# Attention's sweep for the row maximum: two heads at once, each on its own half of the array's rows

## The diff under test

One matmul of the sweep now takes one head against 512 keys with only 64 rows: the first part of the query, without the rest. An even head uses rows 0 to 63 (`q_parts`) and writes bank 0 of `mx`. An odd head uses rows 64 to 127, from a new tile `q_high` that ScalarE fills with one more copy for each unit, and writes bank 1. A piece is thus two heads times 512 keys, where it was one head times 1024. The maximum gives two values a piece instead of one, and `row_max` has 4 columns a head instead of 2. The maximum is now that of scores with rounded queries; the same shift still applies to every key of a row.

```diff
+        q_high = sb("q_high", [P, 2, H // 2, P], F32R)
...
-        peak = sb("row_max", [P, 2, GROUP, 2])
+        peak = sb("row_max", [P, 2, GROUP, C])
...
                     out = sweep_place(x % room)
-                    h, half = un.g * GROUP + x // 2, x % 2
-                    for c in range(2):
-                        ins = pe.matmul(out[:, c, :], q_parts[:, un.j, h, :], k_first[:, un.g, (2 * half + c) * 512:(2 * half + c + 1) * 512], start=True, stop=True)
+
+                    h, keys = un.g * GROUP + x // C * 2, slice(x % C * 512, (x % C + 1) * 512)
+                    pe.matmul(out[:, 0, :], q_parts[0:HALF, un.j, h, :], k_first[0:HALF, un.g, keys], start=True, stop=True)
+                    ins = pe.matmul(out[:, 1, :], q_high[HALF:P, un.j, h // 2, :], k_first[HALF:P, un.g, keys], start=True, stop=True)
                     ins.then_inc(swept.sem, 1)
...
                 def top_of(un, x, room=1):
                     dve.wait_ge(*swept.now(un.u, x + 1))
-                    dve.tensor_reduce(peak[:, un.g, x // 2, x % 2:x % 2 + 1], flat(sweep_place(x % room)[:, :, :]), AX.X, ALU.max).then_inc(peaked.sem, 1)
+                    dve.tensor_reduce(peak[:, un.g, x // C * 2:x // C * 2 + 2, x % C], sweep_place(x % room)[:, :, :], AX.X, ALU.max).then_inc(peaked.sem, 1)
...
                 def first_of_queries(un, bank):
                     act.wait_ge(*q_turned.now(un.u))
                     act.activation(flat(q_parts[:, un.j, group(un.g), :]), po[:, bank, :], ACT.Copy)
+                    odd = po[HALF:P, bank, :].rearrange("p (h two c) -> p h two c", two=2, c=P)[:, :, 1, :]
+                    act.activation(q_high[HALF:P, un.j, un.g * GROUP // 2:(un.g + 1) * GROUP // 2, :], odd, ACT.Copy)
                     act.activation(flat(q_shift[0:HALF, un.j, group(un.g), :]), po[0:HALF, bank, :], ACT.Copy).then_inc(q_rounded.sem, 1)
```

## The program it belongs to

```python
def bidir_gqa_blocks(q, k, v):
    # q (B,S,H,D), k/v (B,S,KVH,D): S=2048, H=8, D=64, KVH=2
    B, S, H, D = q.shape
    kvh = k.shape[2]
    grp = H // kvh
    nb = S // Q_BLOCK
    qb = jnp.moveaxis(q.reshape(B, nb, Q_BLOCK, kvh, grp, D), 1, 0)
    scale = D ** -0.5

    def one_block(q_blk):
        s = jnp.einsum('bqkgd,bskd->bkgqs', q_blk, k).astype(jnp.float32) * scale
        p = jax.nn.softmax(s, axis=-1).astype(v.dtype)
        return jnp.einsum('bkgqs,bskd->bqkgd', p, v)
    ...
```

## Baseline

| | us |
|---|---|
| median of 3 runs | 3420.51 |
| lowest, highest | 3419.77, 3421.53 |
| profiled execution, its own time | 3416.79 |
| its span | 3415.2 |

### Profiler output for the unedited kernel

One profiled execution on the slowest core, in us unless ns is written; L12 is line 12 of the kernel. 1 busy time (PEld: TensorE's weight loads), 2 busy tenths in 40 slices (PEclk: granted clock), 3 DMA queues, 4 the chain that ended last, 5 costly groups with the idle time before them and its releaser, 6 DMA issues. The chain is left out here.

```text
span 3415.2 us, 51270 instructions
## 1 busy us (share of the span) xinstructions
PE 3044.1 (89%) x16920; PEld 2485.0 (73%) x16920; DVE 2378.4 (70%) x2856; ACT 1908.9 (56%) x2444; POOL 535.2 (16%) x582
## 2 busy tenths in 40 slices
PE   7996999579999997999999998899089999999990
PEld 5774887479999896677777776788078888888870
DVE  4554665455555554888888886554379999999977
ACT  4443554233334443688788787222078878888862
POOL 0110000065554551000000000000310111111103
PEclk9998999789999998999999999899599999999995
DMA  4334112221122212000000000654277799977957
GB/s 147 107 107 144 50 62 92 71 81 62 61 64 81 69 62 90 27 18 16 18 18 18 12 12 16 209 184 148 102 259 266 268 351 397 361 250 289 363 188 307
DMA packets 278483, 465.37 MB, mean 136 GB/s; under 512 B 57205, under 2 KB 131957, under 8 KB 277386
## 3 DMA queue, kind: packets, MB, share of 16 engines
q1 hardware_dynamic: 252186, 378.91, 31.9%
q0 software_dynamic: 19456, 60.87, 5.0%
q10 hardware_dynamic: 6768, 24.64, 1.8%
HBM read 357.40 MB, written 107.00 MB: 136 GB/s over the span
## 5 line engine op out<-in xcount | busy, mean ns | idle before, releaser
L1510 DVE TENSOR_TENSOR probs_rest<-probs,probs_first 128x1024 fp32r<-128x1024 f32 x256 | 313.4, 1224 | 83.7 <-ACT probs_first L1566 82.8
L1560 ACT ACTIVATE probs<-scores_by_key 128x1024 f32<-128x1024 f32 x256 | 262.8, 1027 | 139.8 <-PE scores_by_key L1411 139.8
L1496 DVE TENSOR_REDUCE row_max<-scores_by_query 128x1 f32<-128x1024 f32 x251 | 306.3, 1220 | 24.5 <-PE scores_by_query L1423 23.4
L1566 ACT ACTIVATE probs_first<-probs 128x1024 fp32r<-128x1024 f32 x256 | 271.5, 1060 | 8.1
L2287 DVE TENSOR_TENSOR w_piece_rest<-w_up_slots,w_piece_first 128x2048 fp32r<-128x2048 f32 x94 | 215.5, 2293 | 51.9 <-ACT w_piece_first L2208 51.9
L2208 ACT ACTIVATE w_piece_first<-w_gate_slots 128x2048 fp32r x94 | 180.9, 1924 | 123.7 <-issue 71.5
L2287 DVE TENSOR_TENSOR w_piece_rest<-w_down_slots,w_piece_first 128x2048 fp32r<-128x2048 f32 x94 | 215.1, 2289 | 20.6 <-ACT w_piece_first L2208 19.1
L2287 DVE TENSOR_TENSOR w_piece_rest<-w_gate_slots,w_piece_first 128x2048 fp32r<-128x2048 f32 x94 | 215.5, 2293 | 17.7 <-ACT w_piece_first L2208 15.0
L1433 PE MATMUL pv<-probs_first,v_first 128*65 128x512 f32 x512 | 205.6, 402 | 0.7 <-DVE probs_rest L1510 0.7
L2028 POOL DMA_INDIRECT scratch_slot_token<-token_ids,dest x32 | 32.3, 1009 | 1094.6 <-DVE dest L1969 1082.9
L1435 PE MATMUL pv<-probs_rest,v_first 128*65 128x512 f32 x512 | 202.2, 395 | 0.0
(11 more groups left out here) (463 smaller groups left out, 8062.0 us busy)
## 6 DMA issues: line engine op xcount, KB each, us to landing
w_gate_slots<-in_w_gate SPq DMA_DIRECT2D x32, 2048.0 KB, 12.9
w_up_slots<-in_w_up SPq DMA_DIRECT2D x32, 2048.0 KB, 15.9
w_down_slots<-in_w_down SPq DMA_DIRECT2D x32, 2048.0 KB, 9.7
scratch_y<-y_block ACTq DMA_DIRECT2D x47, 512.0 KB, 6.3
scratch_y<-zeros_g SPq DMA_DIRECT2D x17, 512.0 KB
x_in<-in_x SPq DMA_DIRECT2D x16, 512.0 KB, 4.0
scratch_xT<-xT_tile POOLq DMA_DIRECT2D x16, 512.0 KB, 4.4
scratch_feat<-features SPq DMA_DIRECT2D x8, 1024.0 KB, 4.2
```

Source lines behind the costliest of these rows:

```text
L1496: dve.tensor_reduce(peak[:, un.g, x // 2, x % 2:x % 2 + 1], flat(sweep_place(x % room)[:, :, :]), AX.X, ALU.max).then_inc(peaked.sem, 1)
L1510: dve.tensor_tensor(at_slot(p_rest), at_slot(prob), at_slot(p_first).bitcast(F32), ALU.subtract).then_inc(rest_ready.sem, 1)
L1560: act.activation(pair_of(prob[:, s % P_RING, :, :]), pair_of(st[:, s % S_RING, :, :]), ACT.Exp, scale=SCALE).then_inc(exped.sem, 1)
L1566: act.activation(pair_of(p_first[:, s % P_RING, :, :]), pair_of(prob[:, s % P_RING, :, :]), ACT.Copy).then_inc(first_ready.sem, 1)
```

## A guess before measuring

TensorE was taken to set the pace in steady attention, at 2.90 us a step. From 3420.5 us, a 59 us gain less 15 us left 44 us off, plus 6 us for VectorE and ScalarE: 3382 us, range 3362 to 3424.

## On the chip

Run time went up by 0.84%.

| | us |
|---|---|
| before, median | 3420.14 |
| after, median | 3448.93 |
| ratio after/before | 1.0084, 95% interval 1.0072 to 1.0096 |
| span of the profiled execution, before and after | 3415.2 and 3447.5 |

The account below looks back on a forecast made before the run.

Parts of the forecast that it names:

- That the array would run the halves side by side, and what it is worth: TensorE's maximum sweep in attention: two 64-row matmuls run at once, saving up to 0.235 us a step, 59 us in all.
- The loss for going from 128 rows to 64 and back: TensorE, around each sweep pair: switching row counts costs about 0.06 us a step, 15 us in all.
- The way to the other side: TensorE's sweep: matmuls still in series, row-mode changes empty the array, 0.16 us a step, 40 us, giving 3460 us; slower 0.15.
- VectorE and ScalarE: Attention steps: VectorE 93% busy at 2.72 us sometimes holds up TensorE, ScalarE makes an extra copy; some 6 us for both.

## Review

### Why the prediction was wrong

**Main cause.** Each piece of the sweep takes TensorE from 128-row matmuls to 64-row ones and back, and that costs 0.34 to 0.36 us, where running two heads side by side saves only one slot (the time that one matmul of 512 columns holds the array), 0.235 us. The price was measured by itself: a small 64-row matmul put ahead of each piece in the unchanged kernel made it 114.9 us slower, the same matmul over 128 rows 25.2 us, so 89.7 us for 251 pieces, 0.36 us each; the steps of these two kernels, by their traces, are 0.34 us apart. The balance, 0.34 or 0.36 less 0.235, times 251, is 26 to 31 us, and 28.8 us were measured. With both matmuls put back to 128 rows and all the rest of the change kept, the time was that of the kernel before (ratio 1.0002).

**That the array would run the halves side by side, and what it is worth: right.** The two matmuls start 0.01 us apart, and with both on the same half of the rows the kernel took 3509.3 us instead of 3448.9, 60 us more, as forecast for one slot a piece (59 us). The Trainium skill states in "TensorE: Matmul & The Clock Gate", Part 3, that matmuls in distinct row groups run concurrently, and the traces agree.

**The loss for going from 128 rows to 64 and back: the step that failed.** The prediction took 0.06 us, and 0.34 to 0.36 us was measured, about six times as much. It turned a gain of 59 us into a loss. The 0.06 us came from comparing the lengths of two transpose groups in the recurrence, 0.60 and 0.66 us. The length of a record holds only what it takes from its own start. So 0.06 us is one of four parts, the weight load behind the 64-row group that is no longer hidden. The weight load on the way in lengthens a record too, but one of the 64-row group, which the prediction did not compare; and the two waits lie between records. The same trace before the change had nearly the whole price in its starts. Below are first the four transposes among 128-row matmuls only, then four with 64-row matmuls on both sides:

```profile
989.89 0.60 PE L1138 MATMUL bank_fc<-ident_c,T_f 128*128 128x128 f32 x4
990.33 1.06 PE L1121 MATMUL bank_ba<-T_b,M_T_b 128*128 128x128 f32 x8
...
1010.78 0.67 PE L1127 MATMUL bank_fa<-T_f,M_T_f 64*64 64x64 f32 x8
1011.38 0.66 PE L1138 MATMUL bank_bc<-ident_c,T_b 128*128 128x128 f32 x4
1011.97 0.68 PE L1127 MATMUL bank_ba<-T_b,M_T_b 64*64 64x64 f32 x8
```

The loads of the first 64-row group:

```profile
1010.77 0.54 PEld L1127 LDWEIGHTS bank_fa<-T_f,M_T_f 64*64 64x64 f32 x8 [0.17 <-issue]
```

By starts the four transposes take 0.44 us in the first place and 0.59 us in the second. The eight 64-row matmuls take 0.60 us, where their loads follow each other at 0.058 us ((0.54 - 0.135) / 7, with 0.135 us for one), so 0.46 us for eight. The two excesses, 0.15 and 0.14 us, make an estimate of 0.29 us for a visit to 64 rows. With that in the place of 0.06 us the forecast would have been a loss (251 x (0.29 - 0.235) = 14 us). The loads show it as well: they had stood idle for 0.17 us and began within 0.01 us of their matmul, and the transposes behind them had no load made early either, where those ahead of the group had.

The Trainium skill says in "TensorEngine Tiling (Array Packing)", Key Properties, that "Changing tiling mode (not just tile) drains the TensorE". The traces agree: after a 512-column matmul of one row mode, no load and no matmul of the other mode starts sooner than 0.32 us from its start, where 0.23 us is usual (0.32 to 0.33 us for every piece from 1420 to 2080 us, on the way in after the change, and on the way out when the pair was issued twice; after the change the way out takes 0.43 us, with the 0.11 us of the pair's own weight load in it). That the array is emptied in this time is the skill's account; the traces show only the starts.

**The way to the other side: right in its direction, not in its mechanism.** It had the two matmuls still in series, with 0.16 us a step for an emptied array on top, and 3460 us in all. In fact they ran in parallel and the price was more than twice that. In series, on the same half, the kernel took 3509 us.

**VectorE and ScalarE: never put to the test by the change.** VectorE was to become nearly the limit at a step of 2.72 us. The step became longer instead (3.03 us), and VectorE was 84% busy (168.93 of 200 us) where it had been 87%. The 6 us set aside for it and for ScalarE did not come up. The extra copy, the two-value maximum and the new order of pieces are free here within 4 us: with all of them kept and only the 128 rows put back, the kernel took 3424.0 us against 3422.9 us, ratio 1.0002.

### What to carry to other kernels

A pair of 64-row matmuls side by side saves one slot, but each visit to 64 rows among 128-row matmuls cost 0.34 to 0.36 us here, one and a half slots of 512 columns. Since a second pair in the same visit cost one slot and no more, two or more pairs would have to stand together before the packing can pay: by this estimate two pairs save 0.47 us against the 0.34 to 0.36 us. That arrangement was not built here, and it needs room for twice the scores. To price such a switch from a trace, take start-to-start times across it and the idle time ahead of the weight loads, not the lengths of the matmul records: TensorE looks fully busy either way.

### What the runs showed of the hardware that I had not expected

- A visit to 64 rows costs about 0.34 to 0.37 us among matmuls of 512 columns, in four parts of 0.11, 0.11, 0.09 and 0.06 us by the starts in the run with the pair issued twice: a longer wait and a weight load in the open, once on the way in and once on the way out.
- A matmul over 65 rows (`q_shift`, `k_rest`) pays none of it: in the kernel before, two 128-row ones start at 1603.91, two 65-row ones at 1604.38 and two 128-row ones at 1604.85 us, 0.23 us a matmul throughout.
- Two 64-row weight loads into different halves take no longer than one: the first start-to-start time after the change of mode is 0.34 us with both halves (the pair issued twice) and with one alone (both matmuls on the same half).
